# Reordered instruction streams in two stages of a hybrid decoder: GpSimd's fills and page loads in the sample attention, and the slots of the gated delta rule on five engines

## What was changed

In the sample attention GpSimd's steps are put in another order: qx, ones_row, pT and vn are cleared first, then come the loads of the first sequence's value pages, then the clears of spread, Fh and Fl, then the loads of the second sequence's, and the mask own comes last; the counts that VectorE and SyncE wait for follow. In the delta rule the same operations are put in another order within the slot on TensorE, ScalarE, GpSimd and VectorE. No operation is added or taken away.

```diff
--- before.py
+++ after.py
@@ -1893,7 +1893,7 @@
                 if i >= 2:
                     sp.wait_ge(valued, i - 1)
                 else:
-                    sp.wait_ge(consts, 7)
+                    sp.wait_ge(consts, 4)
                 sp.dma_start(vn[:TS, i % 2, :], fv[SEQ + i * TS:SEQ + (i + 1) * TS, :]).then_inc(vn_in[i % 2], 16)
             for b in range(2):
                 sp.dma_start(W.ws[:, b], after_v[:, :, b * P:(b + 1) * P]).then_inc(W.w_in[b], 16)
@@ -1901,22 +1901,22 @@
         @block.gpsimd
         def _(pool):
             step = Chain(pool, consts)
+            step(pool.memset(qx[:], 0.0))
             step(pool.memset(ones_row[:], 1.0))
-            step(pool.memset(qx[:], 0.0))
-            step(pool.memset(Fh[NB * H:, :].bitcast(F32), 0.0))
-            step(pool.memset(spread[:].bitcast(F32), 0.0))
-            step(pool.memset(Fl[NB * H:, :].bitcast(F32), 0.0))
             step(pool.memset(pT[:, NPG, :], 0.0))
             step(pool.memset(vn[:], 0.0))
             for g in range(NPG):
                 load(pool, vp[:, 0, g, :], pool_v, g, v_in[0])
+            step(pool.memset(spread[:].bitcast(F32), 0.0))
+            step(pool.memset(Fh[NB * H:, :].bitcast(F32), 0.0))
+            step(pool.memset(Fl[NB * H:, :].bitcast(F32), 0.0))
+            for g in range(NPG):
+                load(pool, vp[:, 1, g, :], pool_v, NPG + g, v_in[1])
             step(pool.memset(own[:], 1.0))
             step(pool.affine_select(own[:], own[:], [[-QUAD, 4], [-TS, 2], [0, DH]], ALU.is_ge, 0.0, base=0,
                                     channel_multiplier=1))
             step(pool.affine_select(own[:], own[:], [[QUAD, 4], [TS, 2], [0, DH]], ALU.is_ge, 0.0, base=TS - 1,
                                     channel_multiplier=-1))
-            for g in range(NPG):
-                load(pool, vp[:, 1, g, :], pool_v, NPG + g, v_in[1])
             for i in range(2, NB):
                 pool.wait_ge(valued, i - 1)
                 for g in range(NPG):
@@ -2066,7 +2066,7 @@
             dve.tensor_tensor(lnx[:], bc(lfs[:], 1, NB), bc(C["blk"][:NS, 0:NS:TS], 2, H), ALU.mult)
             dve.tensor_reduce(onehot[:], ident.rearrange("p (a t) -> p t a", t=TS), AX.X, ALU.add)\
                 .then_inc(lnx_done, 1)
-            dve.wait_ge(consts, 2)
+            dve.wait_ge(consts, 1)
             for m in range(4):
                 for q in range(2):
                     rows = slice(q * DH, (q + 1) * DH)
@@ -2079,14 +2079,14 @@
                 ins = dve.tensor_reduce(onehot2[:, j, :], half, AX.X, ALU.add)
             rows = slice(NB * H, NF_ROWS)
             dve.tensor_tensor(later[rows], C["tri"][rows, rows], ident[rows, rows], ALU.subtract).then_inc(masks_done, 1)
-            dve.wait_ge(consts, 1)
+            dve.wait_ge(consts, 2)
             dve.wait_ge(l_turned, 1)
             dve.tensor_tensor_scan(F[:, :PAST], ones_row[:], PS[:NB * H, 3:5, :].rearrange("p c x -> p (c x)"), 0.0,
                                    ALU.mult, ALU.add).then_inc(scanned, 1)
             dve.wait_ge(scanned, 1)
             dve.tensor_tensor_scan(F[:, PAST:], ones_row[:, :TS], LN, F[:, PAST - 1:PAST], ALU.mult, ALU.add)\
                 .then_inc(scanned, 1)
-            dve.wait_ge(consts, 5)
+            dve.wait_ge(consts, 7)
             dve.tensor_scalar(Fh[rows, PAST:], later[rows], NEG, None, ALU.mult).then_inc(masks_done, 1)
             dve.wait_ge(scanned, 2)
             dve.tensor_copy(Fh[:NB * H, :], F[:]).then_inc(split, 1)
@@ -3752,11 +3752,12 @@
 
             for t in slots:
                 new, now, old, gone = has(t + 2), has(t), has(t - 1), has(t - 2)
+                if now:
+                    product(t, 0)
                 if old:
                     state_product(t - 1, "ks")
                 if now:
                     rows(t, "k")
-                    product(t, 0)
                     join(t, 0)
                     rows(t, "q")
                 if gone:
@@ -3766,14 +3767,16 @@
                     rows(t, "v")
                 if old:
                     state_product(t - 1, "qs")
+                if new:
+                    grams(t + 2, (0,))
                 if now:
                     join(t, 1)
                 if new:
-                    grams(t + 2, (0, 1))
+                    grams(t + 2, (1,))
+                if old:
+                    solve(t - 1)
                 if new:
                     grams(t + 2, (2,))
-                if old:
-                    solve(t - 1)
                 if now:
                     product(t, 2)
                 if old:
@@ -3887,16 +3890,16 @@
                     store_y(t - 2)
                 if now:
                     copy_product(t, 1)
-                if old:
-                    out_qs(t - 1)
                 if new:
                     decay(t + 2)
                 if old:
+                    out_qs(t - 1)
+                if old:
                     copy_w(t - 1)
-                    gate_z(t - 1)
                 if now:
                     copy_product(t, 2)
                 if old:
+                    gate_z(t - 1)
                     square_y(t - 1)
 
         @block.gpsimd
@@ -3965,19 +3968,19 @@
 
             for t in slots:
                 new, nxt, old = has(t + 2), has(t + 1), has(t - 1)
+                if has(t - 2):
+                    root_y(t - 2)
+                if nxt:
+                    scales(t + 1)
+                    mask_q(t + 1)
                 if old:
                     scale_state(t - 1)
                 if nxt:
                     level(t + 1, 0)
                     level(t + 1, 1)
-                    mask_q(t + 1)
                     expand(t + 1, 1)
-                if old:
-                    root_y(t - 1)
-                if nxt:
+                    low_quarter(t + 1)
                     expand(t + 1, 0)
-                    scales(t + 1)
-                    low_quarter(t + 1)
 
         @block.vector
         def _(dve):
@@ -4094,18 +4097,19 @@
                 if has(t - 2):
                     scale_y(t - 2)
                 if nxt:
-                    substitute(t + 1, 1, 7)
+                    substitute(t + 1, 1, 6)
                 if now:
                     add_join(t, 0)
                 if nxt:
-                    substitute(t + 1, 7, BASE)
+                    substitute(t + 1, 6, BASE)
                 if now:
                     values(t)
                 if new:
                     mask_grams(t + 2, (0,))
-                    mask_grams(t + 2, (1,))
                 if now:
                     add_join(t, 1)
+                if new:
+                    mask_grams(t + 2, (1,))
                 if new:
                     mask_grams(t + 2, (2,))
                 if old:
```

## What the kernel has to compute

```python
def fox_attend_sample(q, k, v, logf, pool_k, pool_v, pool_lf, page_table):
    k_past = pool_k[page_table].reshape(B, -1, H, Dh)
    v_past = pool_v[page_table].reshape(B, -1, H, Dh)
    ...
    s = jnp.einsum('bqhd,bkhd->bhqk', q, k_all, preferred_element_type=F32) * (Dh ** -0.5)
    s = s + Fq[..., :, None] - Fk[..., None, :]
    ...
    p = jax.nn.softmax(jnp.where(mask, s, -jnp.inf), axis=-1)
    return jnp.einsum('bhqk,bkhd->bqhd', p.astype(v_all.dtype), v_all)

def gated_delta_chunked(q, k, v, g, beta, S0):
    ...
    M = jnp.where(strict, jnp.einsum('nbhid,nbhjd->nbhij', kb, kc) * gamma, 0.0)
    Tinv = lax.linalg.triangular_solve(eye + M, jnp.broadcast_to(eye, M.shape), left_side=True, lower=True)
    u = Tinv @ (vc * bc[..., None])
    wk = Tinv @ (kb * jnp.exp(G)[..., None])
    A = jnp.where(tril, jnp.einsum('nbhid,nbhjd->nbhij', qc, kc) * gamma, 0.0)
    def step(S, inp):
        qi, ki, ui, wi, Gi, Ai = inp
        v_new = ui - wi @ S
        o = (qi * jnp.exp(Gi)[..., None]) @ S + Ai @ v_new
        Gl = Gi[..., -1:]
        S = S * jnp.exp(Gl)[..., None] + jnp.einsum('bhcd,bhce->bhde', ki * jnp.exp(Gl - Gi)[..., None], v_new)
        return S, o
```

## The kernel as it stood

| | before |
|---|---|
| median of 3 runs | 4216.1 us |
| lowest, highest | 4210.83, 4220.59 us |
| profiled execution | 4220.59 us, its span 4219.0 us |
| TensorE busy | 3718.5 us, 88% |
| VectorE busy | 2319.5 us, 55% |
| ScalarE busy | 1031.6 us, 24% |
| GpSimd busy | 1304.9 us, 31% |

### Its profile

How to read it: one execution, slowest core, us unless ns; L and a number is a source line. 1 busy time by engine, 2 the same in 40 slices (tenths; PEclk the granted TensorE clock), 3 DMA queues, 4 the chain that set the end, 5 groups by cost and what they waited for, 6 DMA issues and landing times. The chain is left out here.

```text
span 4219.0 us, 64508 instructions
## 1 busy us (share of the span) xinstructions
PE 3718.5 (88%) x23773; PEld 3526.6 (84%) x23773; DVE 2319.5 (55%) x4107; ACT 1031.6 (24%) x1911; POOL 1304.9 (31%) x1034
## 2 busy tenths in 40 slices
PE   8999488865778989999998899867887999999997
PEld 8999377853656889999998899757876999999996
DVE  3155677534653256655655665237864366565654
ACT  2000233215775221111111222014541111111113
POOL 4221333222213333333323233215543233232321
PEclk9999689855898999999999999878897999999998
DMA  5244311022006411111111122222332111111101
GB/s 181 79 151 144 104 46 45 7 64 70 22 11 234 170 44 56 34 55 35 55 35 31 50 90 87 82 70 67 86 76 77 39 51 55 35 50 40 50 30 52
DMA packets 372301, 290.81 MB, mean 69 GB/s; under 512 B 100815, under 2 KB 338703, under 8 KB 371781
## 3 DMA queue, kind: packets, MB, share of 16 engines
q1 hardware_dynamic: 322072, 214.51, 17.6%
q10 hardware_dynamic: 44940, 57.32, 4.0%
q0 software_dynamic: 5120, 16.78, 1.1%
HBM read 216.46 MB, written 74.06 MB: 69 GB/s over the span
## 5 line engine op out<-in xcount | busy, mean ns | idle before, releaser
L1037 PE MATMUL fup_acc<-ffn_high,w_wh 128*128 128x364 f32 (+1 forms) x2112 | 701.9, 332 | 19.2 <-DVE ffn_low L1157 14.5
L1038 PE MATMUL fup_acc<-ffn_low,w_wh 128*128 128x364 f32 (+1 forms) x2112 | 700.0, 331 | 0.0
L1039 PE MATMUL fup_acc<-ffn_high,w_wl 128*128 128x364 f32 (+1 forms) x2112 | 699.8, 331 | 0.0
L1213 DVE TENSOR_TENSOR trunk_xT<-fup_dn,trunk_xT 128x364 f32<-128x364 f32 x528 | 282.6, 535 | 257.3 <-PE fup_dn L1069 257.3
L1037 PEld LDWEIGHTS fup_acc<-ffn_high,w_wh 128*128 128x128 f32 x2112 | 402.0, 190 | 23.0 <-issue 9.4
L1038 PEld LDWEIGHTS fup_acc<-ffn_low,w_wh 128*128 128x128 f32 x2112 | 402.2, 190 | 0.0
L1039 PEld LDWEIGHTS fup_acc<-ffn_high,w_wl 128*128 128x128 f32 x2112 | 402.0, 190 | 0.0
L1067 PE MATMUL fup_dn<-fup_gh,fup_dh 128*128 128x364 f32 (+1 forms) x1056 | 347.0, 329 | 0.0
L1068 PE MATMUL fup_dn<-fup_gl,fup_dh 128*128 128x364 f32 (+1 forms) x1056 | 346.3, 328 | 0.0
L1069 PE MATMUL fup_dn<-fup_gh,fup_dl 128*128 128x364 f32 (+1 forms) x1056 | 345.8, 327 | 0.0
L354 PE MATMUL p_acc<-p_wh,even_in_high 128*128 128x296 f32 (+1 forms) x936 | 281.4, 301 | 10.2 <-DVE even_in_low L393 7.5
(11 more groups left out here) (778 smaller groups left out, 8659.4 us busy)
## 6 DMA issues: line engine op xcount, KB each, us to landing
w_ws<-in_ffn_w_up SPq DMA_DIRECT2D x88, 512.0 KB, 3.8
fup_ds<-in_ffn_w_down SPq DMA_DIRECT2D x22, 1024.0 KB, 5.7
fs_kp<-in_cache_fox_k SPq DMA_DIRECT2D x64, 256.0 KB, 5.1
fs_vp<-in_cache_fox_v POOLq DMA_DIRECT2D x64, 256.0 KB, 5.4
ev<-p_o ACTq DMA_DIRECT2D x104, 148.0 KB, 1.8
p_ws<-in_ev_w_in SPq DMA_DIRECT2D x12, 1184.0 KB, 6.6
qkv<-gqkv_conv ACTq DMA_DIRECT2D x24, 544.0 KB, 2.7
w_ws<-in_od_w_in SPq DMA_DIRECT2D x24, 512.0 KB, 4.1
```

What stands on the lines that cost most here:

```text
L1037: pe.matmul(ps, wh[:, b, k], xh[:, k, c0:c0 + w_], start=(k == 0), stop=False)
L1038: pe.matmul(ps, wh[:, b, k], xl[:, k, c0:c0 + w_], start=False, stop=False)
L1039: mm = pe.matmul(ps, wl[:, b, k], xh[:, k, c0:c0 + w_], start=False, stop=(k == KD - 1))
L1213: dve.tensor_tensor(xT[:, t, c0:c0 + w_], dn[m % 2][:, :w_], xT[:, t, c0:c0 + w_], ALU.add).then_inc(added, 1)
```

## Expected

Behind the attention's first maximum TensorE was taken as always busy, in the delta rule VectorE as nearest its limit (33.14 of 38 us). 4216.1 + 6 (attention) + 3 (delta rule) = 4225 us, range 4203 to 4242.

## On the chip

| | before | after |
|---|---|---|
| median | 4215.41 us (4210.83 to 4220.59, 6 runs) | 4246.06 us (4233.14 to 4257.2, 6 runs) |
| profiled span | 4219.0 us | 4245.6 us |
| attention stage (first page of decays turned to first product of the next stage) | 1292.77 to 1412.79: 120.0 us | 1281.31 to 1410.7: 129.4 us |
| delta rule of the prompt (first gram to first transpose of the samples' stage) | 2811.4 to 3174.9: 363.5 us | 2810.6 to 3198.7: 388.1 us |
| samples' delta stage (to the first product behind it) | 3174.9 to 3247.2: 72.3 us | 3198.7 to 3275.6: 76.9 us |

A forecast was written before the change was run, and what follows sets the result against it.

The forecast's parts named there:

- The attention's start, 9 us later: Sample attention: eight more loads ahead of the head mask move the first maximum from 1313.08 to about 1322, 9 us later.
- Less 2 to 3 us that page loads ahead give back: Sample attention, stage end: page loads then further ahead take 2 to 3 us off the carried delay, leaving +6 us.
- The attention's term: Sample attention: the first maximum's delay carried to the stage's end, less 2 to 3 us for page loads: +6 us.
- The later fill of Fh: Sample attention: the fill waits behind the first eight loads; its chain ends near 1312.5 (estimate), covered by the mask.
- The join behind the gram, at +0.5 us a slot in all: Delta rule: gram starts no earlier, join comes behind it; all the reorderings together +0.5 us a slot, +3 over six.
- The first product ahead of the state product: Delta rule, slot's start: the 1.95 us first product delays the state product VectorE wants, up to 1.3 us (estimate).
- the earlier solve and ScalarE's gate: Delta rule: solve before the third gram and gate after the third copy shorten the outputs' wait by at most 1 us.
- The other side, GpSimd out of VectorE's way: Delta rule: masks and powers move out of VectorE's way, 2.7 us less on seven slots, giving 4203; faster given 0.2.

## Afterwards

### Why the prediction was right about the direction and wrong about the size

The change made the kernel 0.72% slower, 4215.41 to 4246.06 us. The forecast was slower, at 4225 us, with a range up to 4242; the measured time lies above it.

**The main cause.** On TensorE the change puts the first gram of a chunk ahead of the second joining step. (The gram is the product of a chunk's key and query rows, the joining step a row of 64-column products that grows the inverse.) The gram has to wait until VectorE has taken the value rows out of the PSUM bank that it writes. Before, the join's 3.7 us lay in that wait, and TensorE idled 2.5 us behind it. Now TensorE idles 3.3 to 6.1 us, its granted clock falls from 1.00 to 0.50, and gram, join, second gram and the start of the solve run at half clock, the join in 6.8 us, while VectorE, 86% busy before, waits for them. This move alone in the old kernel made it 0.55% slower (23 us, interval 0.38 to 0.72%); the changed kernel with only this move undone was 0.15% slower than the old one (0.03 to 0.26%). With TensorE's wait filled by products that nobody needs, 21.6 of the 24.6 us lost in the delta rule came back, the order being the changed one: what is paid for is mostly the clock. Not all of it: the filled kernel's slots took 38.7 us at a clock of 0.98, and slots of the old order took 37.3 us where their clock was 0.95, so some 1.4 us a slot stay with the order and the filler.

**The attention's start, 9 us later: right.** The forecast moved the head mask behind sixteen page loads instead of eight and put the first maximum 9 us later; from the stage's start it came at 29.2 us instead of 20.3 us, 8.9 us later. With the attention's part of the change alone the stage took 130.4 us instead of 120.0 and the kernel 0.23% longer. Its maximum too came at 29.2 us; the rest of the growth lies behind it, where TensorE's clock fell: it waited 5.9 us for the maximum and the softmax, and the first transposes (L1976) then took 1.97 us at a clock of 0.50 instead of 1.09.

**Less 2 to 3 us that page loads ahead give back: wrong.** Nothing came back. TensorE is busy all the time behind the first maximum and the loads have but two buffers; while the first sequence was late, DMA stood at a share of 0.06 instead of 0.80. The attention's term should have been 9, not 6.

**The later fill of Fh (a tile of the first scores) is covered by the mask: right, but it hid a second delay.** With the mask built ahead of the second loads, the stage still took 125.6 us instead of 120.0, as the first scores came 20.8 us into it instead of 16.2.

**The join behind the gram, at +0.5 us a slot in all: the step that failed.** The forecast said in words that the gram would start no earlier and that the join would come behind it, and then gave the join no price. It cost VectorE 13.6 us of waits over four slots and made the wait for grams 15.7 instead of 5.9 us; the slot went from 39.05 to 43.2 us, +4.15 instead of +0.5. The trace before already had the sign: the granted clock was 0.87 over the slot, and TensorE's bursts behind its 2.5 us wait for that same bank ran at 0.50. Pricing the join at half clock behind the longer wait, at twice its 3.7 us, gives an estimate of 3.7 us a slot; measured were 6.8 - 3.7 = 3.1 us. Over six slots that is 19 to 22 us of the 24.6.

**The first product ahead of the state product, up to 1.3 us a slot against it; the earlier solve and ScalarE's gate, 1 us for it: together near nothing.** With the gram move undone and all of these left in, the delta rule took 359.7 us, against 359.3, 363.5 and 366.4 us in three profiles of the old order. VectorE's wait at the slot's start did not grow by 1.3 us (0.56 us in the changed kernel against 0.43). Only the sum of the parts is measured; that they cancel is not shown.

**The other side, GpSimd out of VectorE's way, 2.7 us a slot: not seen.** The same run bounds it: its slots took 38.0 us at a clock of 0.93, between the 37.3 us at 0.95 and the 39.6 us at 0.87 of the old order.

**What stays open.** The samples' delta stage, whose code is unchanged, took 76.9 us instead of 72.3 in the changed kernel's profile, 74.0 with the gram move alone, and 72.3 to 72.6 in the four others; in the changed kernel TensorE worked at a clock of 0.50 for 30.6 us there (3210.7 to 3241.3 us), before for 23.7 (3184.6 to 3208.3 us), but no run isolates that. How the 1.4 us a slot that stay with the wait filled divide into order, filler and scatter is open too.

### What to carry to other kernels

Work that stands in an engine's wait can be free, as the join was here; before you move it, ask what fills the wait afterwards, and whether the instruction put ahead can start at all at its new place. On TensorE price what follows a longer wait at the half clock, by the rows at 0.50, not by those at 1.00. Where the engine behind a late start is then busy all the time, as in this attention, expect the delay to be carried whole; page buffers that were full early gave nothing back.

### What the runs showed of the hardware

- The granted clock fell to 0.50 at or behind TensorE waits of 2.3 to 6.1 us in the slot and came back while TensorE worked on: in the changed kernel it was 0.50 from 2999 to 3009 us with TensorE busy throughout. Waits of the same length did not always bring it down: the changed kernel's wait of 2.26 us that ended at 2988.81 us did, and with the long wait filled one of 2.26 us that ended at 2944.11 us did not.
- The mean granted clock does not tell the loss. Over four slots it was 0.87 before and 0.84 after, and a slot was 4.15 us longer: what counts here is which work lies in the half-clock stretch and who waits for it.
- The same instructions in the same order took 37.3 us a slot at a mean clock of 0.95 and 39.6 us at 0.87, in one execution of the old delta code. Part of the scatter between profiles of the old order, 359.3 to 366.4 us, can come from there.
- Work added can shorten a program: 24 useless products a full slot, 5.5 us of TensorE time each slot, made it 17 us shorter by the medians (15 us by the ratios).
